# The norm weight of the mixer moved from the tokens to the projection's weight rows

## The edit

The scaling by `g_mix` leaves the tokens. Its vector is loaded as columns, 8 values in each of 128 partitions, instead of being broadcast to 128 x 1024. In the split of a chunk of w_in the rows are scaled by it: ScalarE's rounding takes it as the scale, and VectorE's subtraction becomes a multiply and subtract in one instruction. For the first chunk GpSimd multiplies and then subtracts, two instructions, ahead of some of its constants. The forget gate's weights are scaled by GpSimd before their split. The squares, their sums and the scaling by row of each token tile are halved between ScalarE (columns 0 to 511) and VectorE (512 to 1023). There are 22 warm-up products instead of 36 ahead of the transposes. The weights of the other projections are split as before.

```diff
@@ -80,7 +80,7 @@
 PROJ_USE = {"yc": 2 * W_IN_GROUPS, "ya": 2 * W_IN_GROUPS + 2, "x": 2 * W_IN_GROUPS + 4}
 CHUNKS = [(g, k) for g, (kind, _, _) in enumerate(GROUPS) for k in range(4 if kind in ("yc", "ya") else KD)]
 NCHUNK = len(CHUNKS)
-WARM_UP = 36
+WARM_UP = 22
 NSPLIT = 4
 PAIRS = HEADS // 2
...
@@ -157,12 +157,13 @@
         cc = at("cc", "cc", 0, [P, 4, SEQ])
         u_pad = at("u_pad", "u", 0, [P, 4, SEQ + 2])
         zT = [at("zT0", "cc", 0, [P, 4, SEQ], F32R), at("zT1", "u", 0, [P, 4, SEQ], F32R)]
-        g_mix_b = at("g_mix_b", "gc", 0, [P, D])
+        scaled0 = at("scaled0", "gc", 0, [P, 512])
         conv_s = at("conv_s", "gc", 0, [P, 4, SEQ])
         conv_t = at("conv_t", "gc", 4 * KB, [P, 4, SEQ])
         gate_c = at("gate_c", "gc", 0, [P, KD, SEQ])
         gate_a = at("gate_a", "ga", 0, [P, KD, SEQ])
-        square0 = at("square0", "ga", 0, [P, 512])
+        square0 = [[at(f"square0_{t}{half}", "ga", 4 * KB * t + 2 * KB * half, [P, 512]) for half in range(2)]
+                   for t in range(NT)]
         square1 = at("square1", "att", 0, [P, 512])
         square2 = at("square2", "w", 0, [P, 512])
...
@@ -416,7 +423,7 @@
             for t in range(NT):
                 sp.dma_start(x_res[:, t, :], x[0, P * t:P * t + P, :]).then_inc(x_loaded[t], 16)
                 if t == 1:
-                    sp.dma_start(g_mix_b[:, :], spread(g_mix, D)).then_inc(gmix_loaded, 16)
+                    sp.dma_start(g_mix_col[:, :], g_mix_cols).then_inc(gmix_loaded, 16)
             for u in range(MIXER_USES):
                 if u == 2:
                     sp.dma_start(w_fl[:, :, :], w_in_k[:, :, FORGET_COL:FORGET_COL + HEADS]).then_inc(small_loaded, 16)
...
@@ -544,6 +551,12 @@
                 step(pool.memset(u_pad[:, m, 0:2], 0.0))
             step(pool.memset(tasks[:, :], 0.0))
             step(pool.tensor_copy(tasks[:, 0:E], ident[:, 0:E]))
+            pool.wait_ge(gmix_loaded, 16)
+            pool.wait_ge(high_ready, 1)
+            step(pool.tensor_scalar(scaled0[:, :], chunk_in_ring(0), g_mix_col[:, 0:1], None, ALU.mult))
+            step(pool.tensor_tensor(w_low[0][:, :], scaled0[:, :], w_high[0][:, :].bitcast(F32), ALU.subtract))
+            pool.nop().then_inc(first_low_ready, 1)
+
             for piece in (1, 2):
                 rows = slice(E * piece, E * piece + E)
                 step(pool.tensor_copy(tasks[rows, 0:E], ident[rows, rows]))
@@ -561,9 +574,9 @@
                 step(pool.tensor_tensor(head_rows[:, :], head_rows[:, :], ident[0:3 * 32, 32 * piece:32 * piece + HEADS], ALU.add))
             pool.nop().then_inc(consts_made, 1)
-            pool.wait_ge(high_ready, 1)
-            step(pool.tensor_tensor(w_low[0][:, :], chunk_in_ring(0), w_high[0][:, :].bitcast(F32), ALU.subtract))
-            pool.nop().then_inc(first_low_ready, 1)
+            pool.wait_ge(small_loaded, 16 * 4)
+            pool.tensor_tensor(w_fl[:, :, :], w_fl[:, :, :], g_mix_col[:, :].rearrange("p (k a) -> p k a", a=1)
+                               .broadcast_to([P, KD, HEADS]), ALU.mult).then_inc(fl_scaled, 1)
             pool.wait_ge(cumsum_read, 3)
             step(pool.tensor_copy(c_mid[:, :], c_rest[:, :]))
@@ -574,7 +587,6 @@
             pool.wait_ge(neg_c_ready, 1)
             pool.wait_ge(small_loaded, 16 * 4)
-            pool.wait_ge(h_ready, 2 * NT)
             for m in range(4):
                 if m % 2 == 0:
                     pool.wait_ge(bank_read_v, banks_read(group("cx"), m // 2, False))
...
@@ -658,7 +670,12 @@
                     act.wait_ge(slot_loaded[u % NSLOT], 16 * (u // NSLOT + 1))
                 if c >= NSPLIT:
                     act.wait_ge(chunk_used, c - NSPLIT + 1)
-                act.copy(w_high[c % NSPLIT][:, :], chunk_in_ring(c)).then_inc(high_ready, 1)
+                g, k = CHUNKS[c]
+                if GROUPS[g][0] in PROJ_USE:
+                    ins = act.copy(w_high[c % NSPLIT][:, :], chunk_in_ring(c))
+                else:
+                    ins = act.activation(w_high[c % NSPLIT][:, :], chunk_in_ring(c), ACT.Copy, scale=g_mix_col[:, k:k + 1])
+                ins.then_inc(high_ready, 1)
             def read_bank(g, b):
                 kind, half, _ = GROUPS[g]
@@ -682,9 +699,13 @@
             load_table(ACT.Sqrt, 0)
             for t in range(NT):
                 act.wait_ge(x_loaded[t], 16)
-                for half in range(2):
-                    squares(0, t, half, square0)
+                act.activation(square0[t][0][:, :], x_res[:, t, 0:512], ACT.Square,
+                               accum_out=ss[:, 0, t, 0:1]).then_inc(x_by_scalar, 1)
                 root(0, t)
+                act.wait_ge(x_root_made, t + 1)
+                act.activation(h_tok[:, t, 0:512], x_res[:, t, 0:512], ACT.Copy, scale=rstd[:, 0, t:t + 1])\
+                   .then_inc(h_by_scalar, 1)
+            act.wait_ge(gmix_loaded, 16)
             for i in range(4):
                 act.wait_ge(h_turned, i + 1)
                 t, kk = i // 2, i % 2
@@ -697,7 +718,7 @@
                 if c < NCHUNK:
                     high_part(c)
                 if c == 5:
-                    act.wait_ge(small_loaded, 16 * 4)
+                    act.wait_ge(fl_scaled, 1)
                     act.copy(fl_high[:, :, :], w_fl[:, :, :]).then_inc(fl_high_ready, 1)
                     load_table(ACT.Ln, 1)
                 for g, (kind, half, _) in enumerate(GROUPS):
@@ -863,7 +884,10 @@
             def root_of(which, t):
-                dve.wait_ge(squares_summed, 4 * which + 2 * t + 2)
+                dve.wait_ge(squares_summed, 4 * (which - 1) + 2 * t + 2)
+                finish_root(which, t)
+
+            def finish_root(which, t):
                 dve.scalar_tensor_tensor(out=rstd[:, which, t:t + 1], in0=ss[:, which, t, 0:1], scalar=EPS * D,
                                          in1=ss[:, which, t, 1:2], op0=ALU.add, op1=ALU.add).then_inc(sumsq_ready, 1)
                 dve.wait_ge(root_ready, NT * which + t + 1)
@@ -872,8 +896,14 @@
             def low_part(c):
                 dve.wait_ge(high_ready, c + 1)
-                dve.tensor_tensor(w_low[c % NSPLIT][:, :], chunk_in_ring(c), w_high[c % NSPLIT][:, :].bitcast(F32),
-                                  ALU.subtract).then_inc(low_ready, 1)
+                g, k = CHUNKS[c]
+                low, high = w_low[c % NSPLIT][:, :], w_high[c % NSPLIT][:, :].bitcast(F32)
+                if GROUPS[g][0] in PROJ_USE:
+                    ins = dve.tensor_tensor(low, chunk_in_ring(c), high, ALU.subtract)
+                else:
+                    ins = dve.scalar_tensor_tensor(out=low, in0=chunk_in_ring(c), scalar=g_mix_col[:, k:k + 1], in1=high,
+                                                   op0=ALU.mult, op1=ALU.subtract)
+                ins.then_inc(low_ready, 1)
             def read_bank(g, b):
                 kind, half, _ = GROUPS[g]
@@ -908,12 +938,16 @@
             for t in range(NT):
-                root_of(0, t)
-                dve.wait_ge(gmix_loaded, 16)
-                for half in range(2):
-                    cols = slice(512 * half, 512 * half + 512)
-                    dve.scalar_tensor_tensor(out=h_tok[:, t, cols], in0=x_res[:, t, cols], scalar=rstd[:, 0, t:t + 1],
-                                             in1=g_mix_b[:, cols], op0=ALU.mult, op1=ALU.mult).then_inc(h_ready, 1)
+                dve.wait_ge(x_loaded[t], 16)
+                row = x_res[:, t, 512:1024]
+                dve.scalar_tensor_tensor(out=square0[t][1][:, :], in0=row, scalar=1.0, in1=row, op0=ALU.mult, op1=ALU.mult,
+                                         accum_out=ss[:, 0, t, 1:2]).then_inc(x_by_vector, 1)
+                dve.wait_ge(x_by_vector, t + 1)
+                dve.wait_ge(x_by_scalar, t + 1)
+                finish_root(0, t)
+                dve.engine_nop().then_inc(x_root_made, 1)
+                dve.tensor_scalar(h_tok[:, t, 512:1024], row, rstd[:, 0, t:t + 1], None, ALU.mult).then_inc(h_by_vector, 1)
+            dve.wait_ge(gmix_loaded, 16)
             for i in range(4):
                 if i == 3:
                     dve.wait_ge(first_low_ready, 1)
...
@@ -1192,7 +1226,7 @@
             def turn_h(t):
                 for kk in range(2):
-                    pe.wait_ge(h_ready, 2 * t + kk + 1)
+                    pe.wait_ge(h_by_vector if kk else h_by_scalar, t + 1)
                     for k in range(4):
                         c = P * (4 * kk + k)
                         ins = pe.transpose(ps[4 + 2 * t + kk][:, P * k:P * k + P], h_tok[:, t, c:c + P], ident[:, :])
...
@@ -1583,8 +1617,8 @@
     nc = _bacc.Bacc("TRN2", target_bir_lowering=False, num_devices=1, dynamic_dma_scratch_size=2048)
     arrays, args = {}, []
     for name in _INS:
-        a = _np.asarray(inputs["g_ffn" if name == "g_ffn_cols" else name])
-        if name == "g_ffn_cols":
+        a = _np.asarray(inputs[{"g_ffn_cols": "g_ffn", "g_mix_cols": "g_mix"}.get(name, name)])
```

(21 more changed lines are left out.)

## The program it belongs to

```python
def rmsnorm(x, g):
    y = x * lax.rsqrt(jnp.mean(x * x, axis=-1, keepdims=True) + 1e-5)
    return y * g

h = rmsnorm(x, g_mix)              # x: 256 tokens x 1024, float32
u = h @ w_in                       # w_in: 1024 x 5128
cb, cc, cx, q, k, v, fl, gc, ga = split_cols(u)
y_conv = short_gated_conv(cb, cc, cx, conv_w) @ w_conv_o
y_attn = forgetting_attention(q, k, v, log_sigmoid(fl + b_f)) @ w_attn_o
x = x + (sigmoid(gc) * y_conv + sigmoid(ga) * y_attn) @ w_out
h2 = rmsnorm(x, g_ffn)
x = x + moe_ffn(h2, ...)           # top 4 of 32 experts, 1024 -> 2 x 1024 -> 1024
out = rmsnorm(x, g_final)
```

## Baseline

| what | us |
|---|---|
| time, median of 3 runs (1132.46 to 1134.87) | 1134.38 |
| the profiled execution: its time | 1132.0 |
| its span | 1130.3 |
| TensorE busy (PE) | 1048.0 (93%) |
| VectorE busy (DVE) | 300.1 (27%) |
| ScalarE busy (ACT) | 229.6 (20%) |
| GpSimd busy (POOL) | 72.6 (6%) |
| DMA on the chain of waits that ended last | 38% |
| g_mix broadcast: bytes, issue to landing | 512 KB, 6.5 |
| high part of a chunk, mean (ScalarE, x112) | 0.619 |
| low part of a chunk, mean (VectorE, x111) | 0.803 |

### One profiled run, no edit

One profiled execution on the slowest core, in us unless ns is written; L12 is line 12 of the kernel. 1 busy time (PEld: TensorE's weight loads), 2 busy tenths in 40 slices (PEclk: granted clock), 3 DMA queues, 4 the chain that ended last, 5 costly groups with the idle time before them and its releaser, 6 DMA issues.

```text
span 1130.3 us, 14001 instructions
## 1 busy us (share of the span) xinstructions
PE 1048.0 (93%) x5704; PEld 525.9 (47%) x5704; DVE 300.1 (27%) x617; ACT 229.6 (20%) x532; POOL 72.6 (6%) x106
## 2 busy tenths in 40 slices
PE   8999999999999989989999879999998998989995
PEld 7988997444343333333333333343333333334442
DVE  5467666412121212121212121112121212111211
ACT  5456544311111111111110001111111111111112
POOL 3043722000000000000000000000000000000000
PEclk9999999999999999999999979999999999999998
DMA  9983545899999999999999999999999999999985
GB/s 318 387 321 113 214 164 213 313 426 428 428 429 428 428 428 430 428 429 429 428 430 429 429 429 427 429 427 428 429 429 429 429 428 427 430 429 427 428 364 206
DMA packets 43636, 436.80 MB, mean 386 GB/s; under 512 B 5328, under 2 KB 5328, under 8 KB 18896
## 3 DMA queue, kind: packets, MB, share of 16 engines
q1 hardware_dynamic: 43152, 435.23, 92.4%
q0 software_dynamic: 448, 1.06, 0.3%
HBM read 435.23 MB, written 1.05 MB: 386 GB/s over the span
## 4 chain that ended last, share of the span: by engine, by line
PE 54%; DMA 38%; DVE 4%; ACT 2%; issue 1%; POOL 0%; SPq 0%; DVEq 0%; ACTq 0%
DMA ring<-in_w_down 38%; PE ps L1426 19%; PE ps L1446 16%; PE ps L1223 9%; PE ps L1380 3%; PE ps L1215 2%; PE ps L1411 1%; DVE w_low L875 1%; PE ps L1389 1%; PE ps L1434 1%; DMA g_mix_b<-in_g_mix 1%; ACT act_T L792 1%; ACT p_sb L753 1%; PE ps L1547 1%; DVE p_sb L983 0%
## 5 line engine op out<-in xcount | busy, mean ns | idle before, releaser
L1426 PE MATMUL ps<-ring,xsT 128*64 128x512 f32 x2048 | 453.3, 595 | 2.5 <-DVEq L1170 2.5
L1446 PE MATMUL ps<-ring,act_T 128*64 128x512 f32 x1024 | 242.3, 625 | 59.6 <-DMA ring<-in_w_down 51.4
L1426 PEld LDWEIGHTS ps<-ring,xsT 128*64 128x64 f32 x2048 | 146.1, 137 | 275.6 <-issue 269.8
L1446 PEld LDWEIGHTS ps<-ring,act_T 128*64 128x64 f32 x1024 | 73.8, 143 | 206.3 <-issue 137.5
L1079 DVE TENSOR_SCALAR glu<-ps 128x512 f32<-128x512 f32 x32 | 22.1, 692 | 369.5 <-PE ps L1426 369.5
L1090 DVE SCALAR_TENSOR_TENSOR ys_low<-ps,slot_gate,ys_high 128x512 fp32r<-128x512 f32 x32 | 24.0, 751 | 352.8 <-ACT ys_high L796 352.8
L788 ACT ACTIVATE sig<-glu 128x512 f32<-128x512 f32 x32 | 20.2, 630 | 440.6 <-DVE glu L1079 440.6
L1223 PE MATMUL ps<-hT,w_high 128*128 128x256 f32 x576 | 108.5, 288 | 0.6 <-DVEq L920 0.4
L875 DVE TENSOR_TENSOR w_low<-ring,w_high 128x512 fp32r<-128x512 f32 x111 | 87.4, 803 | 55.5 <-ACT w_high L661 55.1
L1223 PEld LDWEIGHTS ps<-hT,w_high 128*128 128x128 f32 x576 | 89.3, 191 | 2.0 <-issue 0.9
L661 ACT CAST w_high<-ring 128x512 fp32r<-128x512 f32 x112 | 67.9, 619 | 69.8 <-PE ps L1223 58.9
(11 more groups left out here) (239 smaller groups left out, 630.4 us busy)
## 6 DMA issues: line engine op xcount, KB each, us to landing
ring<-in_w_gate_up SPq DMA_DIRECT2D x128, 2048.0 KB, 26.8
ring<-in_w_down SPq DMA_DIRECT2D x63, 2048.0 KB, 23.8
ring<-in_w_in SPq DMA_DIRECT2D x20, 1024.0 KB, 14.2
ring<-in_w_out SPq DMA_DIRECT2D x4, 1024.0 KB, 4.9
ring<-in_w_conv_o SPq DMA_DIRECT2D x2, 1024.0 KB, 14.0
ring<-in_w_attn_o SPq DMA_DIRECT2D x2, 1024.0 KB, 14.0
ring<-in_w_down SPq DMA_DIRECT2D x2, 1024.0 KB, 7.9
x_res<-in_x SPq DMA_DIRECT2D x2, 512.0 KB, 3.7
```

The source lines that it names most:

```text
L1426: ins = pe.matmul(bank[lo:lo + 64, :], xsT[parity][:, k, stationary], ring[:, s, 512 * g:512 * g + 512], start=(k == 0), stop=(k == KD - 1))
L1446: ins = pe.matmul(ps[7][64 * half:64 * half + 64, :], act_T[:, lo:lo + 64], w[:, 512 * half:512 * half + 512], start=(k == 0), stop=(k == ...
```

## On the chip

Slower: a run takes 0.54% more time than it did.

The changed kernel takes 1140.3 us (median of 5 runs, 1138.71 to 1140.97), the kernel before 1134.38 us (5 runs, 1132.46 to 1135.08). The ratio is 1.0054 with a 95% interval of 1.0040 to 1.0069: about 6 us slower. The span of the profiled execution went from 1130.3 to 1137.0 us, 6.7 us more.

A forecast was written before the change was run, and what follows sets the result against it. The prediction took DMA, streaming the experts' weights at 427 GB/s, to set the time, its start moved by the first product. 1134.4 + 0.5 us for the later first product gave 1134.9 us, between 1132.9 and 1138.3 us.

The forecast's parts named there:

- The start: Ahead of the first product: scaling and first high part gain 1.4 us, GpSimd's multiply outweighs it; first product 0.5 us late.
- GpSimd's added multiply: First chunk, behind the high part: multiplying 128x512 by g_mix takes 1.9 to 2.3 us before the 1.28 us subtraction.
- some 10 ns a chunk, mostly under TensorE's products: Later split parts: the scaled forms cost ScalarE and VectorE this little, mostly hidden while TensorE multiplies.
- The clock: TensorE idle from about 10.9 to 14.2 us: if the clock falls for 6 us of products, 3 us more, about 1138 us.
- The end: Experts' weight stream starts only when projections free the ring, so the first product's 0.5 us shift reaches the end unchanged.

## Afterwards

### Why the prediction was wrong

The forecast was 1134.9 us, 0.5 us more than before, within 1132.9 to 1138.3; measured were 1140.3 us. The main cause of the slowdown is a thing that the forecast did not have at all: TensorE's program became 28 instructions shorter, and its last products then come to it one instruction packet later. With 28 empty instructions put back, and nothing else changed, the kernel took 1.0029 times the time before instead of 1.0054: 2.8 of the 6 us, known to about 2 us. The scaled forms of the split are some 1.7 us of it, the fallen clock behind the start some 1.5 us.

- **The start, right in its mechanism.** The forecast had the second token tile scaled near 8.5 us (measured 8.55) and ScalarE's first high part done near 10.4 us (10.13). It said that GpSimd's added multiply gives this gain back, and nearly all of it was: TensorE waited for GpSimd and started at 13.52 us against 13.68 before. The size was off: the multiply took 1.57 us, not 1.9 to 2.3, because its time was scaled from an instruction half as wide, as if there were almost no fixed part. The start came 0.16 us earlier instead of 0.5 later.
- **A step that failed: "some 10 ns a chunk, mostly under TensorE's products".** The scaled high part takes 722 ns against 620, the scaled low part 751 against 692, so 102 and 59 ns. Elsewhere this hides, but in attention ScalarE and VectorE take turns on the chain of waits, and TensorE waits for both. Of the 1.7 us that this stretch grew (36.59 to 38.26), 0.4 us are the high parts on the chain. The low parts on it grew by 1.4 us, and most of that is not the longer instruction: two of them, running at the same time as an operation of GpSimd, take 1.29 and 1.28 us, where before they took 0.69 and GpSimd's was the stretched one. With g_mix left out of the rows, and so with the plain forms, both the short times and the stretch of 36.58 us came back. The median then was 1.8 us lower, which alone is within the 2 us to which such a difference is known; the same edit made beside 28 empty instructions, and beside a filled gap, won 1.7 and 3.2 us. The forecast names no row for its 10 ns. The page before had a hint: `ys_high<-ps,slot_gate`, with a scale per partition, takes 687 ns against 630 for `sig<-glu` of the same 128x512, though it also reads from another memory. The Trainium skill, "ScalarE: Activation LUTs", section "What ACT_TABLE_LOAD costs", says that each operand given as a pointer of one value per partition adds about 93 ns to an activation. The trace agrees: 722 - 620 = 102 ns.
- **The clock, named as the way to a slower end, half its price.** The forecast said that TensorE would have nothing between 10.9 and 14.2 us and that the clock might fall; it put 3 us on that and left it out of the likeliest sum. There was a gap of 2.94 us (10.58 to 13.52), and then the granted clock was 0.57 from 15 to 19 us, which is the lower of its two levels (1.2 GHz against 2.4) for most of it: 99 products took 13.59 us instead of 12.10. With the two other causes taken out (28 empty instructions, g_mix left out of the rows), 1.6 us were left (ratio 1.0014, 1.0004 to 1.0024). It cost 1.5 and not 3 us because the low level lasted from about 15.0 to 18.3 us here, not for the first 6 us of products. The gaps ahead of the first product and their outcomes in all the profiled executions: 0.38 us (the kernel before), 1.44 us, and no gap: the clock stayed. 2.25, 2.84, 2.84, 2.94 and 3.69 us: it fell, every time. The Trainium skill, "TensorE: Matmul & The Clock Gate", section "What's actually happening", calls the throttled state the default, which activity lifts. The trace agrees in kind: the same 256 columns took 0.18 us each in the first 22 warm-up products and 0.13 us in the 8 behind the transposes.
- **The end, the step whose failure cost most: the sum let a shift of the first product reach the end one for one and had no other term there.** The first half held: the kernel was 3.36 us behind the old one at the end of attention and still 3.54 us behind it at VectorE's last part. Then 3.2 us came on top, of which 2.7 are a longer wait for the last products' issue (3.6 us against 0.94) and 0.5 a lower clock for these products behind that wait. Of the eight profiled executions, the two with the short program (the changed kernel, and it with g_mix left out of the rows of the weights) issued them 2.3 and 2.4 us behind the second of the last two instruction packets. The six with a longer program did not wait for that packet: five issued them before it or with it, one 1.2 us behind it, and all at most 1.2 us after VectorE was done. The Trainium skill, "Runtime: NRT & Kernel Launch", section "Instruction fetch mechanics", says that instructions come in blocks of 16 KiB, one after the other, and that a taken branch whose target lies outside what is loaded must wait for its block. That agrees with what is seen: 26 instruction packets of 0.43 MB together, some 16 KB each, and a wait of this kind right behind the jump over the tasks not needed. That in the shorter program the last products lie one block further on, seen from the jump's target, is inferred from this: the addresses are in no trace, and the packets do not name their engine.

What stays open: the three causes sum to some 6 us, as measured, and with all of them nearly undone (gap filled by 22 products, which also gives the program its length back, and g_mix left out of the rows) the ratio was 1.0003. But what the fallen clock costs in the end is read from the traces and from those 1.6 us; the direct comparison does not show it. With the program's length given back by empty instructions, the gap still open, the ratio was 1.0029; with it given back by the 22 products that fill the gap, it was 1.0031 (1.0015 to 1.0047), where the forms alone explain some 0.0016 of it. Of that rest the trace shows 0.6 us that were not won back at the start (ScalarE waits 2.23 us for GpSimd's scaling of the forget gate's weights, which is hidden as long as TensorE is slow), and in that one execution 1.4 us as a low clock in the router and 1.4 us as a low clock in the last 32 products. How often the last two occur was not tried.

### What to carry to other kernels

When a kernel has a jump near its end, its time can depend on where its last instructions lie. Here a program 28 instructions shorter, 1100 us ahead of the end, cost 2.8 us. So compare the end of both traces before giving a change credit or blame, and try empty instructions. Moving a scale from one place into an operation that repeats 80 times costs 0.1 us each time that operation's engine is on the chain, and it can bring it to run at the same time as an operation of another engine that stretches it; look at the stage where TensorE waits for it, not at the mean. And when the work ahead of TensorE is made faster by unequal amounts, see what TensorE does in the gap that opens: warm-up products have to reach the new start.

### What the hardware showed unexpectedly

- Two instruction packets 3.1 to 3.2 us apart at the end of the program of both kernels. Where the last products waited for a packet, they were issued 2.3 to 2.9 us behind it, and 28 instructions more or less decide which packet that is.
- A gap of 2.25 us or more in TensorE's work at the start was followed, within 1.6 us of the first product, by about 3 us at the lower clock, in all five executions that had one; a gap of 1.44 us was not.
- Where an operation of VectorE (a low part, 128x512) and an addition of GpSimd (128x256) started within 0.05 us of each other, one of the two was stretched: GpSimd's in the kernel before (1.24 us instead of 0.73, VectorE's 0.69), VectorE's in the changed one (1.29 us instead of 0.74, GpSimd's 0.73).
- GpSimd's multiply by a value per partition took 1.57 us for 128x512, where the kernel before has 1.14 us for 128x256: twice the width is 1.4 times the time.
- One float32 product of 512 columns in the program is recorded as two matmuls (6 became 12, 5.32 us).
